# One layer of a hybrid encoder on eight cores: paired scan outputs, chunk recursion out of PSUM, and a reordered front

## What was changed

1. SP loads x tiles 9 to 15 right behind tile 8, then C and the masks. The identity is the second transfer of ScalarE's queue instead of a late one.
2. ScalarE's exponential and sine move from step 5 of the tile loop to step 3, ahead of its two casts.
3. On GpSimd's queue the load of the U weights moves from ahead of the powers to the first `BA` factor, five stores of weights one factor pair later, the load of the z_b weights from ahead of the `BA` factors to the thirteenth.
4. VectorE's ten C factors get temporaries of their own (`SC`) and no longer wait for `ba`. The other six move from VectorE's chunk stage to GpSimd, behind its `BA` factors and VectorE's ten.
5. The copies of the `ut` tiles alternate between ScalarE and VectorE.
6. In the chunk stage ScalarE copies the second chunks to `SE` and the first chunks to `SX`, both out of PSUM; VectorE reads the first chunks out of PSUM and the second from `SE`. A bank is free once VectorE is done (`sf`, `sb`).
7. Output tiles come in pairs, even and odd set together (order yf, yf, yb, yb), and the matmuls over 64 rows alternate between the row halves and the two banks. TensorE no longer waits for all `fin` first: it waits for the exponentials of attention before the fifth tile and for `fin` before the seventh.
8. Each gate product moves behind one of the first four `gelu` tiles in VectorE's order.

```diff
@@ late_ring
-        for gb in range(8):
-            out += [("yf", 8 * blk + gb), ("yb", 8 * blk + gb)]
+        for gb in range(0, 8, 2):
+            out += [(kind, 8 * blk + gb + gp) for kind in ("yf", "yb") for gp in range(2)]
@@ build
-    M.SE = [sb("SE%d" % i, P2_ + 2048 * i, [128, 512], F32) for i in range(4)]
+    M.SE = [sb("SE%d" % i, P2_ + 1024 * i, [128, 2, 128], F32) for i in range(4)]
+    M.SC = [sb("SC%d" % i, P2_ + 4096 + 2304 * i, [128, 4, 9, 16], F32) for i in range(2)]
@@ freed
-        if kind in ("sf", "sb"):
-            return S("sev"), 2 * n + (1 if kind == "sf" else 2)
-        if kind == "bex":
-            return S("bexv" if n % 2 else "bex"), n // 2 + 1
+        if kind in ("bex", "ut"):
+            return S(kind + "v" if n % 2 else kind), n // 2 + 1
@@ sync_program
+        for i in range(9, 16):
+            load_x(i)
         Y.wait_ge(S("wa_cast"), 5)
...
-        load_x(9)
...
-        for i in range(10, 16):
-            load_x(i)
@@ gpsimd_program
-        w_in_cols(M.wU[:], 0, 512, "d_wu")
...
-        w_in_cols(M.wzb[:], 3584, 512, "d_wzb")
...
-                if k % 2 == 0 and k < 10:
-                    store_WA(1, k // 2)
+                if k == 0:
+                    w_in_cols(M.wU[:], 0, 512, "d_wu")
+                elif k in (2, 4, 6, 8, 10):
+                    store_WA(1, k // 2 - 1)
+                elif k == 12:
+                    w_in_cols(M.wzb[:], 3584, 512, "d_wzb")
...
-        G.wait_ge(S("ca"), 16)
+        G.wait_ge(S("ca"), NCA)
+        for n in range(16 - NCA):
+            dst, c1, f1, c2, f2 = output_factors((NCA + n) // 2)[n % 2]
+            if n:
+                G.wait_ge(S("ga"), n)
+            gt(M.SCG[0][:], c1, f1, ALU.mult).then_inc(S("gam"), 1)
+            gt(M.SCG[1][:], c2, f2, ALU.mult).then_inc(S("gam"), 1)
+            G.wait_ge(S("gam"), 2 * n + 2)
+            gt(dst, M.SCG[0][:], M.SCG[1][:], ALU.subtract).then_inc(S("ga"), 1)
@@ tensor_program
-        T.wait_ge(S("fin"), 32)
...
             if m >= 8:
                 T.wait_ge(*freed(LATE, m - 8))
+            elif m == 4:
+                T.wait_ge(S("exp"), 80)
+            elif m == 6:
+                T.wait_ge(S("fin"), 32)
             if kind in ("yf", "yb"):
+                if n % 2:
+                    continue
+                if m >= 7:
+                    T.wait_ge(*freed(LATE, m - 7))
...
                     for lo, hi, c0 in segs:
                         if d == 0:
-                            mm(o_[lo:hi], M.UTr[:, 2 * g2 + gp, c0:c0 + hi - lo], M.Wt[:, 2 * g2 + gp, :], True, False)
+                            for gp in range(2):
+                                mm(ps[(m + gp) % 8][lo:hi, cols], M.UTr[:, 2 * g2 + gp, c0:c0 + hi - lo],
+                                   M.Wt[:, 2 * g2 + gp, :], True, False)
                         for k, ca in enumerate((M.CAre, M.NCAim)):
+                            for gp in range(2):
+                                rows = slice(64 * gp, 64 * gp + 64)
+                                ins = mm(ps[(m + gp) % 8][lo:hi, cols], M.SX[rows, 16 * d + g2, k, c0 + 1:c0 + 1 + hi - lo],
...
@@ scalar_program
             if i == 2:
-                A.wait_ge(S("d_wa0"), 32)
-                for blk in (0, 1):
-                    A.activation(out=M.WA[:, :, blk, :], in_=M.WAf[:, :, blk, :], func=AF.Copy).then_inc(S("wa_cast"), 1)
-            if i == 4:
                 A.wait_ge(S("pw_e"), 1)
                 A.activation(out=M.pex[:], in_=M.pex[:], func=AF.Exp).then_inc(S("pw_exp"), 1)
...
+            if i == 2:
+                A.wait_ge(S("d_wa0"), 32)
+                for blk in (0, 1):
+                    A.activation(out=M.WA[:, :, blk, :], in_=M.WAf[:, :, blk, :], func=AF.Copy).then_inc(S("wa_cast"), 1)
...
-            elif kind == "ut":
+            elif kind == "ut" and n % 2 == 0:
...
-                A.activation(out=M.SE[k % 4][:], in_=pt[:], func=AF.Copy).then_inc(S("sev"), 1)
-                if k:
-                    s_first(k - 1)
-                if k == 31:
-                    s_first(k)
+                first, second = pairs(pt[:], d)
+                A.activation(out=M.SE[k % 4][:], in_=second, func=AF.Copy)
+                A.activation(out=M.SX[:, 16 * d + n, :, 2:257:2], in_=first, func=AF.Copy).then_inc(S("se"), 1)
@@ vector_program
-        V.wait_ge(S("ba"), 16)
...
+            elif kind == "ut" and n % 2 == 1:
+                V.wait_ge(S("ut_mm"), n + 1)
+                V.tensor_copy(out=M.UT[:, 2 * n:2 * n + 2, :].rearrange("p g c -> p (g c)"), in_=ps[m % 8][:]).then_inc(S("utv"), 1)
...
-                V.wait_ge(S("sev"), k + 1)
-                first, second = pairs(M.SE[k % 4][:], d)
+                V.wait_ge(S("se"), k + 1)
+                first, second = pairs(ps[m % 8][:], d)[0], M.SE[k % 4]
...
-                if d == 1 and NCA + n < 16:
-                    output_matrix(NCA + n)
...
-        for v in range(4):
-            V.wait_ge(S("d_szr"), 16 * (v + 1))
-            tt(M.HB[v][:], M.HB[v][:], M.szr[:], ALU.mult).then_inc(S("hbz"), 1)
...
+            elif kind == "gelu" and n < 4:
+                V.wait_ge(S("d_szr"), 16 * (n + 1))
+                tt(M.HB[n][:], M.HB[n][:], M.szr[:], ALU.mult).then_inc(S("hbz"), 1)
```

More of the change, by code:

```diff
@@ L801, in tensor_program @@
                     T.wait_ge(S("bexv"), 8)
-                    T.wait_ge(S("ut"), 16)
+                    T.wait_ge(S("ut"), 8)
+                    T.wait_ge(S("utv"), 8)
                 for ri in range(2):
@@ L811, in tensor_program @@
         T.wait_ge(S("se"), 32)
-        T.wait_ge(S("ca"), 16)
+        T.wait_ge(S("ca"), NCA)
+        T.wait_ge(S("ga"), 16 - NCA)
         T.wait_ge(S("bbb"), 1)
@@ L898, in tensor_program @@
                     T.wait_ge(S("even_x"), 95 if blk == 0 else 127)
-                gp = gb % 2
-                rows = slice(64 * gp, 64 * gp + 64)
+                d = 0 if kind == "yf" else 1
+                segs = [(0, 128, 64)] if blk == 0 else [(0, 64, 0), (64, 128, 192)]
+                done = S("yf_mm" if d == 0 else "y_mm")
                 for gl in range(4):
-                    g2 = 4 * (gb // 2) + gl
-                    o_ = pt[:, gl * 128:(gl + 1) * 128]
-                    segs = [(0, 128, 64)] if blk == 0 else [(0, 64, 0), (64, 128, 192)]
-                    d = 0 if kind == "yf" else 1
+                    g2, cols = 4 * (gb // 2) + gl, slice(gl * 128, (gl + 1) * 128)
                     for lo, hi, c0 in segs:
                         if d == 0:
-                            mm(o_[lo:hi], M.UTr[:, 2 * g2 + gp, c0:c0 + hi - lo], M.Wt[:, 2 * g2 + gp, :], True, False)
+                            for gp in range(2):
+                                mm(ps[(m + gp) % 8][lo:hi, cols], M.UTr[:, 2 * g2 + gp, c0:c0 + hi - lo],
+                                   M.Wt[:, 2 * g2 + gp, :], True, False)
                         for k, ca in enumerate((M.CAre, M.NCAim)):
-                            ins = mm(o_[lo:hi], M.SX[rows, 16 * d + g2, k, c0 + 1:c0 + 1 + hi - lo],
-                                     ca[rows, 16 * d + g2, 1 - d:9 - d, :].rearrange("p j h -> p (j h)"),
-                                     d == 1 and k == 0, k == 1)
-                if kind == "yb":
-                    ins.then_inc(S("y_mm"), 1)
-                else:
-                    ins.then_inc(S("yf_mm"), 1)
+                            for gp in range(2):
+                                rows = slice(64 * gp, 64 * gp + 64)
+                                ins = mm(ps[(m + gp) % 8][lo:hi, cols], M.SX[rows, 16 * d + g2, k, c0 + 1:c0 + 1 + hi - lo],
+                                         ca[rows, 16 * d + g2, 1 - d:9 - d, :].rearrange("p j h -> p (j h)"),
+                                         d == 1 and k == 0, k == 1)
+                                if gl == 3 and hi == 128 and k == 1:
+                                    ins.then_inc(done, 1)
             elif kind == "gelu":
@@ L1039, in scalar_program @@
         A.dma_start(out=M.identf[:], in_=dr["c_identf"]).then_inc(S("d_ll"), 16)
+        A.dma_start(out=M.ident[:], in_=dr["c_ident"]).then_inc(S("d_id"), 16)
         for ri, nm in enumerate(("ssm_lam_re", "ssm_lam_im")):
@@ L1046, in scalar_program @@
         A.dma_start(out=M.drow[:], in_=dr["ssm_d"].rearrange("(g h) -> g h", h=16)).then_inc(S("d_bias"), 16)
-        A.dma_start(out=M.ident[:], in_=dr["c_ident"]).then_inc(S("d_id"), 16)
         A.preload_act_table_set("natural_log_exp_and_others")
@@ L1094, in scalar_program @@
                 A.preload_act_table_set("natural_log_exp_and_others")
+            if i == 2:
+                A.wait_ge(S("d_wa0"), 32)
+                for blk in (0, 1):
+                    A.activation(out=M.WA[:, :, blk, :], in_=M.WAf[:, :, blk, :], func=AF.Copy).then_inc(S("wa_cast"), 1)
         A.preload_act_table_set("silu_and_others")
-        def s_first(k):
-            A.wait_ge(S("sev"), k + 1)
```

(16 more changed lines are left out.)

6 lines of the change are left out of this document (4 added, 2 removed).

## What the kernel has to compute

```python
h = rms_norm(x, norm_w)
u_a, z_a, q, k, v, z_b, g = split(h @ w_in)           # u_a, z_a, v, z_b: 512 columns each
# attention branch: 3 dilated windows ((128,1),(512,4),(2048,16)), 8 heads of 64, merged by softmax of the lse
y_b = (attn * silu(z_b)) @ w_proj_attn
# state-space branch: 32 groups of 16 channels, 64 complex states per group, forward and backward
for direction in (0, 1):
    ab = exp(lam * dt);  bb = (ab - 1) / lam * B      # per group, all complex
    x[t] = ab * x[t -+ 1] + bb @ u[t]                 # associative scan over 2048 tokens
    y_s += Re(C @ x)
y_s = gelu(y_s + D * u)
y_a = (glu_val * sigmoid(glu_gate) * silu(z_a)) @ w_proj_ssm     # glu_val, glu_gate = split(y_s @ w_glu + b)
mix = sigmoid(g_a) * y_a + sigmoid(g_b) * y_b
x = x + mix @ w_out
```

## Baseline

| | |
|---|---|
| time, median of 3 runs | 955.72 us (955.25 to 957.46) |
| the profiled execution | 957.68 us |
| its span on the slowest core (core 6) | 956.6 us (the others 940.0 to 950.6) |
| busy: TensorE / its weight loads | 762.7 us (80%) / 437.8 us (46%) |
| busy: VectorE, ScalarE, GpSimd | 503.3 (53%), 408.8 (43%), 421.9 us (44%) |

### One profiled run, no edit

The page is one execution under the profiler, slowest core; times in us unless marked ns, Lnnn a source line. Parts: engine busy times, 40 slices in busy tenths (PEclk is TensorE's granted clock), DMA queues, the critical chain, the costliest instruction groups (busy, mean ns, idle before and its releaser), DMA issues.

```text
span 956.6 us, 18571 instructions; the slowest of 8 cores (940.0 to 956.6 us)
## 1 busy us (share of the span) xinstructions
PE 762.7 (80%) x5712; PEld 437.8 (46%) x5785; DVE 503.3 (53%) x1028; ACT 408.8 (43%) x814; POOL 421.9 (44%) x911
## 2 busy tenths in 40 slices
PE   0746888886688698788765667999999899898996
PEld 0524546333445455455443445655644344343442
DVE  2568738798678467857853423341154333343342
ACT  2467644774265556746755331421432112021120
POOL 3479960007999999999999700000000000000000
PEclk9979988998798799989986765985899999999998
DMA  9878240014363348457809110000720040311403
GB/s 179 216 201 133 29 105 1 29 45 128 38 86 32 69 69 132 103 92 102 129 11 242 46 36 32 1 1 1 262 91 1 23 153 1 121 57 37 140 0 133
DMA packets 104057, 79.08 MB, mean 83 GB/s; under 512 B 77824, under 2 KB 92504, under 8 KB 102104
## 3 DMA queue, kind: packets, MB, share of 16 engines
q1 hardware_dynamic: 77784, 61.08, 23.3%
q0 software_dynamic: 25504, 16.52, 12.8%
q10 hardware_dynamic: 672, 0.29, 0.2%
HBM read 79.46 MB, written 29.34 MB: 114 GB/s over the span
## 4 chain that ended last, share of the span: by engine, by line
PE 56%; DVE 11%; issue 9%; ACT 9%; POOL 8%; DMA 4%; SPq 3%; DVEq 0%; ACTq 0%; POOLq 0%
PE ps L299 56%; POOL SCG L478 4%; ACT PT L1169 2%; POOL BA L478 2%; DVE SCG L1226 2%; SPq L340 2%; DVE HB L1226 2%; DMA xin<-x 1%; DVE PT L1226 1%; DVE qbf L1226 1%; DMA szr<-szb_d 1%; ACT rden L1151 1%; ACT rden L1150 1%; DMA out<-xres 1%; ACT QKT L1026 1%
## 5 line engine op out<-in xcount | busy, mean ns | idle before, releaser
L299 PE MATMUL ps<-WA,xnT 128*128 128x512 bf16 (+1 forms) x986 | 160.5, 318 | 49.3 <-DVE qbf L1226 44.1
L299 PEld LDWEIGHTS ps<-WA,xnT 128*128 128x128 bf16 x1024 | 82.2, 104 | 119.1 <-issue 75.6
L299 PE MATMUL ps<-xnT,wg 128*128 128x512 bf16 x501 | 115.0, 379 | 0.6
L1226 DVE TENSOR_TENSOR PT<-PT,s_band 128x1024 bf16<-128x1024 bf16 (+2 forms) x64 | 62.9, 985 | 65.1 <-ACT PT L1169 64.9
L1169 ACT ACTIVATE PT<-ps 128x1024 bf16<-128x1024 f32 (+2 forms) x64 | 61.0, 954 | 69.3 <-PE ps L299 69.1
L1219 ACT ACTIVATE sga<-ps,bias 128x512 f32<-128x512 f32 x32 | 22.0, 687 | 142.1 <-PE ps L299 142.1
L299 PEld LDWEIGHTS ps<-xnT,wg 128*128 128x128 bf16 x512 | 50.1, 98 | 60.4
L478 POOL TENSOR_TENSOR SX<-SUE,PRE 128x64 bf16<-128x64 f32 x127 | 70.4, 555 | 0.0
L299 PE MATMUL ps<-wo,mixT 128*128 128x512 bf16 x251 | 60.3, 401 | 11.3 <-DVE mixT L1226 10.9
L299 PE MATMUL ps<-QKT 64*128 64x128 bf16 (+3 forms) x624 | 50.1, 288 | 23.4 <-ACT PT L1169 11.5
L299 PE MATMUL ps<-PT,VA 128*128 128x64 bf16 (+3 forms) x496 | 55.8, 281 | 6.9 <-DVE PT L1226 6.9
(11 more groups left out here) (183 smaller groups left out, 1574.2 us busy)
## 6 DMA issues: line engine op xcount, KB each, us to landing
xin<-x SPq DMA_DIRECT2D x16, 512.0 KB, 8.0
xres<-x SPq DMA_DIRECT2D x16, 512.0 KB, 4.0
out<-xres SPq DMA_DIRECT2D x16, 512.0 KB, 4.7
VA<-vtok SPq DMA_DIRECT2D x64, 64.0 KB, 3.7
wg_d<-w_in POOLq DMA_DIRECT2D x4, 1024.0 KB, 9.8
wg<-wg_d SPq DMA_DIRECT2D x4, 1024.0 KB, 12.8
wa_d<-w_in POOLq DMA_DIRECT2D x15, 256.0 KB, 4.7
WA<-wa_d SPq DMA_DIRECT2D x3, 1280.0 KB, 6.0
```

What stands on the lines that cost most here:

```text
L299: return T.matmul(out, lhsT, rhs, start=start, stop=stop, skip_group_check=True)
L1226: return V.tensor_tensor(out=out, in0=in0, in1=in1, op=op)
```

## Timing with the edit

Run time went down by 7.2%.

The median of the runs is 888.75 us against 956.59 (ratio 0.9281, 95% interval 0.9244 to 0.9317): 7.2% faster, within the range of 881 to 911. Executions in which half of the cores show a lower granted clock (here one of four, 949.92 us) stand in the medians given here and are left out of every ratio and comparison; without it the median is 887.09. The profiled execution took 886.46 us; its slowest core is core 4, with a span of 885.4.

What follows compares the result with a forecast made beforehand. Bounds: engine waits in the front and block 0's output stage, TensorE at low clock in block 1's. Front 20.3, block 0 21.7, gelu 2.4, block 1 16.6: 61.0 us off 957.68, 896.7; median 2.0 lower, forecast 895, range 881 to 911.

Steps and rivals of the forecast that it cites:

- the first rival: Output stage of block 1: the clock stays high as two matmuls run at once, 7.3 us better, 888; chance 0.20.
- Tile loop: Front: earlier sine (3.7 us) and earlier load of tile 9 (4.65 us) gain 8.4 us, taken as 7.8.
- C factors: Front: VectorE starts its ten C factors at 115.6, needs 24.0 us plus 11.8 for exclusion with GpSimd, ends at 151.4.
- the later of my two bounds: Front, C factors: VectorE and GpSimd exclude each other fully, so VectorE ends at 151.4; alone it would end at 139.6.
- Copies of `UT`: Front: the copies, halved over two engines, take about 4 and 5 us and no longer decide; a last copy of 0.9.
- Chunk stage: Chunk stage: TensorE decides at 2.39 us a pair, 40.4 us against 49.35, a gain of 8.9 us.
- Their first input now lies in PSUM [...] no worse: Chunk stage: VectorE's recursion instructions are no slower reading PSUM, nearest row 299 ns for 128 columns.
- Block 0: Output stage of block 0: no stops, tiles in pairs, 5 us at the low clock, ends 573.3 instead of 595.0, 21.7 us.
- gelu of block 0: Block 0's gelu transposes run at the high clock throughout, about 7.3 us instead of 9.73: 2.4 us less.
- The gate products' delay of the linear unit: Block 0's linear unit: moved gate products come 3 us late for VectorE, costed at 0, at most 2 us.
- Block 1: Output stage of block 1: 4 us high clock, then 19.6 low, 24.7 us against 41.3, a gain of 16.6 us.
- Pairs "as free": Output stages: half-row matmuls of two groups overlap on different row halves, so two groups take 3.5 us instead of 6.1.

Runs made afterwards that it cites:

- tile by tile run: The changed kernel with the matmuls of a pair of output tiles issued one tile after the other, as before the change: 921.3 us.
- the first such run: The changed kernel with each forward pair's all-row matmuls first, starting a sum several times per bank (part of the result missing): 885.47 us, ratio 0.9247.

## Review

### Why the prediction was right, and where not

- **The time:** 888.75 lies in the range, but partly by luck. The range reached down to 881 to take in the first rival, and that rival came true; the tile loop's shortfall then brought the time back towards the forecast.
- **Tile loop:** wrong. "I take 7.8" was the sum of two delays of ScalarE. Behind tile 9 it isn't ScalarE that paces the loop but VectorE, and the earlier sine puts GpSimd's products beside it. All the front's edits but the early sine give 6.4 us (117.7 with the sine late, 124.1 before), with it 2.7; the early sine without the reorder of the loads (122.4) can't be told from either. I had counted the exclusion of the two engines for the C factors and not for the loop.
- **C factors:** the end was right (151.4, measured 150.97), its parts not: VectorE began at 122.83 instead of 115.6, and lost 4.3 us beside GpSimd instead of 11.8 (its first two factors took 9.08 us, up to 131.91, two later ones 4.78): 122.83 + 24.0 + 4.3 = 151.1. The two errors belong together. Beside each other VectorE's products took 1.65 us and GpSimd's last sum 1.61, alone 0.75 and 1.27: they take turns, as the later of my two bounds had it, and what GpSimd has done before VectorE begins can't delay it. So the 5 us missing in the loop did not move the factors' end. The chunk stage still lost 3 us: the U projections now run to 154.46, behind the factors, where I had TensorE stop until 152.1. The Trainium skill's page "SBUF — State Buffer" (Who interferes with whom) agrees with these rows, and with the recursion's: it exempts VectorE instructions with at most one SBUF input (outside its two-port modes).
- **Copies of `UT`:** "no longer decide" was wrong: TensorE stops 2.01 us where I had a last copy of 0.9. I halved the 16 copies and forgot that VectorE's eight follow eight of `Bex`: 155.18 to 164.84, against 8.5 us of transposes on TensorE.
- **Chunk stage:** right (9.0 of 8.9), for TensorE's pace of 2.39 us a pair. "Their first input now lies in PSUM [...] no worse" was right for a reason that I didn't have, see above.
- **Block 0:** 22.6 of 21.7 us. The step at 2.4 GHz is 0.44, as costed (0.455); the 5 us at the low level that I assumed did not come, and the stops and last copies were 2.2 us (0.91 for a copy of `yf`, 1.32 for the last of `yb`) where I had 1.1.
- **gelu of block 0:** 2.3 of 2.4. The gate products' delay of the linear unit, costed at 0 to 2 us, was 0.4 (28.12 us from the linear unit to block 1's first tile, 27.75 before and 27.75 with the gate products back).
- **Block 1:** wrong. "It began at the high level and fell within 4 us [...] I expect that again" failed: it stayed at 1.00, and the term was 25.1 instead of 16.6. That was the first rival, at 0.20; the tile by tile run shows that the pairs are the cause. The gelu behind it gained another 1.9 us, starting at the high clock instead of the low one.
- **Pairs "as free":** shown by the rows with two half-row matmuls starting together. Most of the gain of a step I had not named. Two steps for one group take 0.80 us, one for two groups 0.46; the overlap saves one gap of 0.08 between half-row matmuls, and the rest comes from the two groups' sharing of the two changes between all-row and half-row matmuls, 0.30 us a step.

### What to carry to other kernels

Before an engine is started earlier, look at which engine will be running beside it: a wait taken out of one chain is worth only what the busiest engine of that stretch (here VectorE, 38.28 of 42 us) leaves, and two SBUF inputs beside a busy GpSimd took VectorE's instructions to 1.4 to 2.2 times their time (492 ns against 347, 1.65 us against 0.75), one in PSUM did not. Before a difference of 1 us between two traces is explained, look at how far runs with the same code lie apart (here 4 us). On TensorE put matmuls of one shape behind each other, and half-array ones where another half has work: that saves the changes. Here the pairs also kept the clock; with all all-row matmuls first it fell again in places.

### What I had not expected of the hardware

- TensorE starts half-row matmuls of the two halves together even when two of one half are issued ahead of two of the other (548.64, above).
- The clock falls without any stop: 0.64 and 0.57 with the tiles one by one, 1.00 with the same matmuls in pairs. Why is open.
- With the all-row matmuls first, TensorE stands in block 1 with nothing to wait for that the profile shows, up to 2.7 us at a time on the slowest core of the first such run:

```profile
604.78 0.24 PE L300 MATMUL ps<-CAre,SX 64*64 64x128 bf16 x1 [2.69 <-issue]
```

A load of 16 KB on an instruction queue starts at 602.36, within this stop. That TensorE waits for its own code is an explanation that I haven't tested.
